# A chunked state-space scan whose value products are turned round, with growth rows broadcast from memory

### What is the reference?

```
h_t = exp(dt_t * a) * h_{t-1} + dt_t * x_t B_t^T
y_t = h_t C_t
y   = y + D * x
out = rmsnorm(y * silu(z)) @ w_ssd_o
```

```
y[t] = sum_{s<=t} (B_s . C_t) exp(cum_t - cum_s) dt_s x_s  +  exp(cum_t) * (C_t . state)  +  D * x[t]
state = exp(cum_end) * state + sum_s exp(cum_end - cum_s) dt_s x_s B_s^T
```

### Which lines change?

The value products swap their operands: x is stationary (64 columns, one head) and the decayed table moves, so a head's result has its 64 channels on partitions, two heads to a PSUM tile. The state's product is turned round in the same way, in four products of 128 columns. The growth exp(cum), before a table with one column for each head and position on partitions, is now taken from the transposed cum as rows, stored to memory, and loaded for each step as a broadcast over 64 partitions, twice, into one buffer (256 KB; 12 of 16 steps). The turn of y and the semaphores for it go. VectorE takes everything in at once, and adds to yx in the same step.

```diff
     def act_d(self, act):
...
-        act.activation(self.ec[:], self.cum[:], ACT.Exp)
+        act.activation(self.e[:, PROMPT], self.cumt[:], ACT.Exp).then_inc(self.grown, 1)
...
+        act.wait_ge(self.grown, 1)
+        act.dma_start(self.d["ec_rows"].rearrange("k (h i) -> h k i", h=SSD_HEADS),
+                      self.e[:, PROMPT].rearrange("h (k i) -> h k i", k=TT)).then_inc(self.rows_stored, 16)
...
-        y = s.over("sc_y", [P, HPG, HEAD_P], F32, y_at)
+        grown = s.over("sc_grown", [P, XC, P], F32, y_at)
...
+            def load_grown(v):
+                g, k, _ = where(v)
+                rows = d["ec_rows"][k:k + 1, g * HPG * P:(g + 1) * HPG * P].rearrange("a (j u i) -> a u j i", u=2, i=P)
+                for u in range(2):
+                    sp.dma_start(grown[u * HEAD_P:(u + 1) * HEAD_P], rows[:, u].broadcast_to([HEAD_P, XC, P])).then_inc(
+                        grown_landed, 16)
...
             for v in range(STEPS):
...
                 if v + TT < STEPS:
                     sp.wait_ge(stored[v % TT], 16 * (v // TT + 1))
                     sp.dma_start(ring[:, v % TT], of_state("ssd_state", v + TT)).then_inc(landed[v % TT], 16)
+                following_v = v + 1 if (v + 1) % TT else v + 2
+                if v % TT and following_v < STEPS:
+                    sp.wait_ge(gained, v + 1)
+                    load_grown(following_v)
...
-            def turn_y(v):
-                pe.wait_ge(y_done, v + 1)
-                for j in range(XC):
-                    mm = pe.transpose(pt[:, j, :], y[:, 2 * j:2 * j + 2, :].rearrange("p a b -> p (a b)"),
-                                      c["ident"][:])
-                mm.then_inc(turned, 1)
...
                 if k:
-                    mm = pe.matmul(pyo[:].rearrange("p a b -> p (a b)"), xbct[:, DI + GROUPS + g, pos], state[:, g],
-                                   start=True, stop=True)
+                    for j in range(XC):
+                        mm = pe.matmul(pyo[:, j, :], state[:, g, j * P:(j + 1) * P], xbct[:, DI + GROUPS + g, pos],
+                                       start=True, stop=True)
                 mm.then_inc(carried, 1)
...
                 for e in range(HPG):
-                    mm = pe.matmul(pyd[:, e, :], m[:, v % 2, e, :], xt[:, v % 2, e, :], start=True, stop=True)
+                    half = slice(e % 2 * HEAD_P, (e % 2 + 1) * HEAD_P)
+                    mm = pe.matmul(pyd[half, e // 2, :], xt[:, v % 2, e, :], m[:, v % 2, e, :], start=True, stop=True)
                 mm.then_inc(multiplied, 1)
...
-            def add_dx(v):
-                dve.wait_ge(turned, v + 1)
-                dve.wait_ge(weighed_d, v + 1)
-                dve.tensor_tensor(yx[:, v % 2], yx[:, v % 2], pt, ALU.add).then_inc(gained, 1)
-
             def take_in(v):
 
                 g, k, _ = where(v)
-                dve.wait_ge(multiplied, v + 1)
                 st = state[:, g].rearrange("p (a b) -> p a b", a=HPG)
+                dve.wait_ge(carried, v + 1)
                 if k:
-                    o(dve.tensor_tensor(y[:], pyo[:], of_heads(ec, v), ALU.mult))
-                    o.settle()
-                    dve.tensor_tensor(y[:], y[:], pyd[:], ALU.add).then_inc(y_done, 1)
+                    dve.wait_ge(grown_landed, 32 * grown_by(v))
+                    o(dve.tensor_tensor(grown[:], grown[:], pyo[:], ALU.mult))
                     dve.wait_ge(scaled, g * (TT - 1) + k)
                     dve.tensor_tensor(st, st, pst[:], ALU.add).then_inc(state_done, 1)
+                    dve.wait_ge(weighed_d, v + 1)
+                    o.settle()
+                    o(dve.tensor_tensor(yx[:, v % 2], yx[:, v % 2], grown[:], ALU.add))
+                    o.settle()
                 else:
-                    dve.tensor_copy(y[:], pyd[:]).then_inc(y_done, 1)
                     dve.tensor_copy(st, pst[:]).then_inc(state_done, 1)
+                    dve.wait_ge(weighed_d, v + 1)
+                dve.wait_ge(multiplied, v + 1)
+                dve.tensor_tensor(yx[:, v % 2], yx[:, v % 2], pyd[:], ALU.add).then_inc(gained, 1)
...
                     step(v)
-                    add_dx(v - 1)
                     read_state(v)
```

More of the change, by code:

```diff
@@ L474, in _ @@
             w.begun = False
-            sp.wait_ge(steps.rows_stored, 16)
+            sp.wait_ge(steps.rows_stored, 32)
             for v in range(FIRST_ROWS):
@@ L661, with __init__ @@
 class StepSizes:
-    def __init__(self, s, d, c, dt_raw, ec, wend, cdec, log_dt_cum, dtr, dxs, scratch, pct, pex):
+    def __init__(self, s, d, c, dt_raw, wend, cdec, log_dt_cum, dtr, dxs, scratch, pct, pex):
         H = SSD_HEADS
         self.d, self.c, self.dt_raw, self.dxs = d, c, dt_raw, dxs
-        self.ec, self.wend, self.cdec, self.log_dt_cum, self.dtr = ec, wend, cdec, log_dt_cum, dtr
+        self.wend, self.cdec, self.log_dt_cum, self.dtr = wend, cdec, log_dt_cum, dtr
         self.t, self.ab, self.e, self.sq, self.p, self.dts, self.dta = (
@@ L681, in __init__ @@
         self.pct, self.pex = pct, pex
-        self.dve_order, self.act_order, self.pe_order, self.ready, self.exped, self.expand_landed, self.rows_stored = (
-            s.sem("dt_" + n) for n in ("dve", "act", "pe", "ready", "exped", "expand_landed", "rows_stored"))
+        self.dve_order, self.act_order, self.pe_order, self.ready, self.exped, self.expand_landed, self.rows_stored, self.grown = (
+            s.sem("dt_" + n) for n in ("dve", "act", "pe", "ready", "exped", "expand_landed", "rows_stored", "grown"))
         self.expand = scratch
@@ L786, in pe_sums, with scan @@
         mm.then_inc(self.pe_order, 1)
-def scan(nc, d, c, xbct, zt, dxs, ec, wend, cdec, log_dt_cum, scratch, y_at, seg, ring_at, following, conv_stored, rows_landed, masked, spare):
+def scan(nc, d, c, xbct, zt, dxs, wend, cdec, log_dt_cum, scratch, y_at, seg, ring_at, following, conv_stored, rows_landed, masked, spare):
     W = HPG * HEAD_P
@@ L825, in scan @@
         px = s.ps("sc_px", [P, HPG, HEAD_P])
-        pyd = s.ps("sc_pyd", [P, HPG, HEAD_P])
-        pyo = s.ps("sc_pyo", [P, HPG, HEAD_P])
+        pyd = s.ps("sc_pyd", [P, XC, P])
+        pyo = s.ps("sc_pyo", [P, XC, P])
         pst = s.ps("sc_pst", [P, HPG, HEAD_P])
@@ L830, in scan @@
         xb = s.ps("sc_xb", [P, 2, 4, STATE])
-        pt = pyd[:].rearrange("p a b -> p (a b)").rearrange("p (j n) -> p j n", j=XC)
         exped, fronted, taken, ready, mixed_up = (s.sem("sc_" + x) for x in (
             "exped", "fronted", "taken", "ready", "mixed_up"))
[L835 to L838, removed]
+        carried, multiplied, scaled, state_done = (s.sem("sc_" + x) for x in (
+            "carried", "multiplied", "scaled", "state_done"))
+        grown_landed, weighed_d, gained, gated, weighed, dve_order = (s.sem("sc_" + x) for x in (
+            "grown_landed", "weighed_d", "gained", "gated", "weighed", "dve"))
         diag_ready, on_rows, outer, stepped, read_out = (s.sem("sc_" + x) for x in (
@@ L848, in slot_of, with grown_by @@
             return (v + AHEAD // 2) % AHEAD
+        def grown_by(v):
+            return v - v // TT
         def where(v):
@@ L871, in _ @@
                 sp.dma_start(ring[:, v], of_state("ssd_state", v)).then_inc(landed[v], 16)
+                if v == 0:
+                    load_grown(1)
             for v in range(STEPS):
@@ L994, in _ @@
                 if v:
-                    turn_y(v - 1)
                     pe.wait_ge(state_done, v)
@@ L1012, in _ @@
                     rows_of_sample(v + 1)
-            turn_y(STEPS - 1)
         @block.scalar
@@ L1151, in _ @@
                 take_in(v)
-            add_dx(STEPS - 1)
             dve.wait_ge(sample_x, 2)
@@ L3226, in build_layer @@
                 dt_raw = s.sb("dt_raw", [SSD_HEADS, COLS])
-                ec, wend, cdec, log_dt_cum, dtr = (s.sb("t_" + n, [P, TT, SSD_HEADS]) for n in (
-                    "ec", "wend", "cdec", "log_dt_cum", "dtr"))
+                wend, cdec, log_dt_cum, dtr = (s.sb("t_" + n, [P, TT, SSD_HEADS]) for n in (
+                    "wend", "cdec", "log_dt_cum", "dtr"))
                 dxs = s.sb("dxs", [P, DI, 2, DEC])
@@ L3232, in build_layer @@
                     stored = project_ssd(nc, d, c, tiles_of_c, h, zt, xbct, tails, conv_s, dt_raw, gates_raw, w,
-                                (ec, wend, cdec, log_dt_cum, dtr, dxs),
+                                (wend, cdec, log_dt_cum, dtr, dxs),
                                 mixed[0:SSD_HEADS].rearrange("p a b -> p (a b)")[:, D_INNER:2 * D_INNER], seg, rows_landed, masked)
-                scan(nc, d, c, xbct, zt, dxs, ec, wend, cdec, log_dt_cum, mixed, dt_at, seg, ring_at, w_ssd_merge, stored, rows_landed, masked, r)
+                scan(nc, d, c, xbct, zt, dxs, wend, cdec, log_dt_cum, mixed, dt_at, seg, ring_at, w_ssd_merge, stored, rows_landed, masked, r)
             merge_ssd(nc, d, c, zt, r, h, mixed, w_ssd_merge, w_qk)
@@ L3486, in build_program @@
```

(1 more changed line is left out.)

### What does the profiler show before the change?

One profiled execution on the slowest core, in us unless ns is written; L12 is line 12 of the kernel. 1 busy time (PEld: TensorE's weight loads), 2 busy tenths in 40 slices (PEclk: granted clock), 3 DMA queues, 4 the chain that ended last, 5 costly groups with the idle time before them and its releaser, 6 DMA issues. The chain is left out here.

```text
span 1739.0 us, 33511 instructions
## 1 busy us (share of the span) xinstructions
PE 1634.0 (94%) x12964; PEld 1485.1 (85%) x12964; DVE 962.3 (55%) x1526; ACT 701.4 (40%) x1401; POOL 682.9 (39%) x376
## 2 busy tenths in 40 slices
PE   6999998887999999979998999999999999999999
PEld 5999996556899998546666899988799999999999
DVE  4577676997511463167773355533164688888200
ACT  4333336886511431245554324334323444444221
POOL 2334345985444333034444340012243444444443
PEclk9999998988999999979999999999999999999999
DMA  4222334552223554123003325445323222222233
GB/s 141 86 80 89 96 109 167 204 190 105 78 92 95 187 158 128 53 83 137 1 1 94 138 86 182 170 139 209 150 96 136 85 97 85 96 87 91 85 95 117
DMA packets 62845, 196.33 MB, mean 113 GB/s; under 512 B 7748, under 2 KB 20548, under 8 KB 59332
## 3 DMA queue, kind: packets, MB, share of 16 engines
q1 hardware_dynamic: 61444, 192.97, 33.2%
q10 hardware_dynamic: 1312, 2.14, 0.4%
HBM read 173.95 MB, written 22.14 MB: 113 GB/s over the span
## 5 line engine op out<-in xcount | busy, mean ns | idle before, releaser
L271 POOL TENSOR_TENSOR mm_ring<-mm_raw,mm_ring 128x1024 fp32r<-128x1024 f32 x153 | 376.1, 2459 | 689.7 <-ACT mm_ring L244 550.5
L244 ACT CAST mm_ring<-mm_raw 128x1024 fp32r<-128x1024 f32 x160 | 167.8, 1049 | 489.4 <-PE up_pp L283 229.1
L283 PE MATMUL up_pp<-h,mm_ring 128*128 128x260 f32 x2112 | 254.6, 283 | 2.6 <-DVE h L3087 2.0
L283 PEld LDWEIGHTS up_pp<-h,mm_ring 128*128 128x128 f32 x2112 | 254.0, 188 | 3.0 <-issue 3.0
L283 PE MATMUL ssd_pp<-h,ssd_ring 128*128 128x260 f32 x1872 | 227.6, 284 | 3.0 <-POOL ssd_ring L271 3.0
L283 PEld LDWEIGHTS ssd_pp<-h,ssd_ring 128*128 128x128 f32 x1872 | 227.0, 190 | 3.2 <-issue 3.2
L271 POOL TENSOR_TENSOR ssd_ring<-mixed,ssd_ring 128x1024 fp32r<-128x1024 f32 x41 | 99.4, 2425 | 166.3 <-ACT ssd_ring L244 150.4
L283 PE MATMUL up_pp<-act_t,mm_ring 128*128 128x260 f32 x1056 | 127.2, 282 | 2.6 <-POOL mm_ring L271 2.6
L283 PEld LDWEIGHTS up_pp<-act_t,mm_ring 128*128 128x128 f32 x1056 | 127.0, 188 | 2.8 <-issue 2.8
L283 PE MATMUL nq_pp<-h,mm_ring 128*128 128x260 f32 x960 | 119.9, 285 | 1.5 <-DVE nq_swapped L1410 1.5
L283 PEld LDWEIGHTS nq_pp<-h,mm_ring 128*128 128x128 f32 x960 | 117.1, 188 | 2.4 <-DVE nq_swapped L1410 1.7
(11 more groups left out here) (416 smaller groups left out, 2862.3 us busy)
## 6 DMA issues: line engine op xcount, KB each, us to landing
mm_raw<-in_w_up SPq DMA_DIRECT2D x44, 512.0 KB, 3.7
mixed<-in_w_ssd SPq DMA_DIRECT2D x41, 512.0 KB, 3.5
mem_ring<-in_mem_kv SPq DMA_DIRECT2D x16, 1024.0 KB, 5.7
mm_raw<-in_w_ssd_merge SPq DMA_DIRECT2D x24, 512.0 KB, 3.5
mm_raw<-in_w_mkv_qm SPq DMA_DIRECT2D x24, 512.0 KB, 3.6
mm_raw<-in_w_qk SPq DMA_DIRECT2D x20, 512.0 KB, 4.3
sc_seg<-cum_rows SPq DMA_DIRECT2D x16, 512.0 KB, 4.7
mixed<-in_ssd_state SPq DMA_DIRECT2D x16, 512.0 KB, 3.9
```

The costliest lines, as they stand in the source:

```text
L244: act.copy(self.ring[:, b % 2, 0], self.raw[:, b % 2]).then_inc(self.high, 1)
L271: pool.tensor_tensor(self.ring[:, u, 1], self.raw[:, u], self.ring[:, u, 0].bitcast(F32), ALU.subtract).then_inc(self.low, 1)
L283: last = pe.matmul(out(n), self.ring[:, b % 2, wn, k], x[:, xn, chunk + k, part], start=start and k == 0 and wn + xn == 0, stop=stop and k ...
```

### How fast was the old version?

| | before |
|---|---|
| median of 3 runs | 1747.71 us (1745.85 to 1749.52) |
| the profiled execution, own time | 1740.93 us |
| span of its profile | 1739.0 us |
| busy share of the span: PE, PEld | 94%, 85% |
| busy share: DVE, ACT, POOL | 55%, 40%, 39% |
| stretch from 286 to 410 us (the scan): PE, DVE, ACT, POOL busy | 101.97, 116.91, 101.25, 109.35 of 124.00 us |
| DMA share in that stretch | 0.51, 182 GB/s |

### What happened to the run time?

Run time went up by 0.68%.

| | before | after |
|---|---|---|
| median, 6 runs each | 1747.53 us (1745.85 to 1749.52) | 1760.13 us (1754.19 to 1763.09) |
| ratio, 95% interval | | 1.0068 (1.0051 to 1.0085) |
| the profiled execution, own time; span | 1740.93; 1739.0 us | 1759.82; 1758.0 us |
| the scan: first value product to the end of the last add into yx | 287.6 to 409.9, 122.3 us | 289.1 to 426.8, 137.7 us |

The kernel became slower by 0.68%, 11.9 us by the ratio. The two profiled executions are 18.9 us apart: 15.4 of it is the scan, and 3.5 lies in stages that the change does not touch. The scan holds the loss.

The account below looks back on a forecast made before the run. VectorE was taken to bound the scan, with GpSimd nearly as full. 10.8 us more for the adds, less 2.4 and about 1 saved, gave net 7.4 and 1755 us, range 1744 to 1768; slower 0.66, same 0.21, faster 0.13.

Parts of the forecast that it names:

- The add waits for GpSimd's running operation: Scan, twelve carried steps: the add to yx with both operands in SBUF waits 0.9 us each, 10.8 us more.
- The add finds GpSimd between operations: Strongest rival, scan: in most steps no wait, twelve steps stay at 7.74 us, 3.4 us saved, 1744 us.
- The growth rows: Scan, loads into one buffer: some 5 us until needed against 4.7 us to landing; a miss would add.
- What the change saves: Scan: 4 x 0.6 = 2.4 us less in steps without a carried state, about 1 less at the end.
- TensorE's chain: Scan: TensorE gets no longer chain; products with 64 stationary columns take 71 ns each in the attention.

### Why was the prediction right, and the term it undersized?

The kernel was forecast at 1755 us, slower, and came out at 1760.13, slower by 0.68%. The main cause is two waits that the change put on the vector engine, which already bounded the scan: an add with both operands in SBUF that stands behind GpSimd's operations, 9.3 us, and growth rows that are issued late, 7.3 us. With the product kept in PSUM, so that the add does not wait, the kernel was still 0.54% slower than before; with a second buffer for the rows alone 0.34%. With both done it was level with the kernel before (1.0006, 0.9996 to 1.0016), and with the product in PSUM and the rows' load moved ahead in the queue, one buffer as in the change, it was 0.17% faster (0.03 to 0.30%).

*The add waits for GpSimd's running operation: right, in mechanism and size.* The forecast was 0.9 us in each of 12 steps, 10.8 us. The twelve adds took 17.5 us where 0.68 each would be 8.2, so 9.3 us. The single waits run from 0.1 to 1.4 us, so the 0.9 is a mean and not what a step shows. In the step read, GpSimd's product ended at 336.91 and the add at 337.45, 0.54 us behind it, and eleven of the twelve adds end so. With the growth product kept in PSUM the same add took 679 ns. The add from which the forecast drew the rule shows the same in the kernel before: 21 of the 22 at L3109 run beside a GpSimd operation and take 2.47 us, and the one that does not takes 0.70. The Trainium skill, SBUF — State Buffer, section "Who interferes with whom", says that a vector instruction with two SBUF inputs contends with a GpSimd instruction that reads SBUF, and its section "SBUF: two separate sides" that whichever starts first has the shared ports for the whole instruction and the other is fully blocked. The trace agrees: 2.02 us beside a running GpSimd operation against 0.68, and GpSimd's mask operation 1.54 us against 1.09 when it came second.

*The add finds GpSimd between operations (the strongest way the other way): it happened once.* Of the twelve adds only the last, after GpSimd's work on the scan's tables was done, took 0.68 us.

*The growth rows: the term put at nothing.* The forecast set about 5 us until the rows are needed against 4.7 us to landing, called a miss something that would add, and put nothing in the sum. Six of the twelve loads were late, 7.3 us in all. Neither size was far off: in those six steps the rows were wanted 5.3 us after the add for which the load waits, and both halves had landed 4.6 to 5.6 us after the first was issued. What was missing is that the load did not leave when its buffer was free, but 0.8 to 2.4 us later, because the queue stood in another wait: 71.7 us in the scan for the stores of sample states, 33.4 before the change. Those stores now leave right behind three loads and take a median of 6.2 us to land, 2.7 before; that the one makes the other was not tested. With the load moved ahead of that wait, and the product in PSUM, it left 0.03 us after the add, both halves landed within 4.0 us, and the rows' wait went from 10.9 us to nothing. The Trainium skill, DMA: Bandwidth & Descriptors, section "Anatomy of one DMA — SWDGE (gpsimd) path", says that DMA engines do not wait on semaphores and that such a wait happens on the issuing sequencer before dispatch. The trace agrees for SyncE's queue: in nine steps the rows' load is issued 0.4 us behind the reload that waits for the store.

*What the change saves: smaller than forecast.* The forecast was 2.4 us for the four steps without a carried state and about 1 at the end. In the kernel without either wait (product in PSUM, rows' load moved ahead) the scan is 1.8 us shorter than before (122.3 to 120.5). From one add into yx to the next, the three steps without a carried state that lie between two adds took 6.66 us each, against 7.0, 9.2 and 7.6 before, so 3.9 us less. Most of that is not the operation saved. In the two long steps of before, products of TensorE ran at the lower of its two levels, 1.2 of 2.4 GHz; in the longest one the value products took 3.62 us instead of 2.00, and the vector engine waited 0.8 us for them and 1.2 for a tile that ScalarE makes from the next products. Only some 0.35 us a step, not 0.6, is left if 7.0 is taken as the undisturbed step. The eleven carried steps took 7.85 us against 7.73, 1.3 us more. One cause is seen in the timeline: the add that was dropped from between the sample state's step and its read had covered the step's last 0.1 us, on which the read waits. The first and the last step together took 0.8 us more; at the end the vector engine got there 1.8 us ahead of GpSimd's scaling of the state and waited for it, 0.6 before.

*The sum.* The changed kernel's scan is 17.2 us longer than that of the kernel without either wait: 9.3 for the adds, 7.3 for the rows, 0.6 unexplained. Less the 1.8 saved, that is the 15.4 us between the profiles. The forecast's net was 7.4: the adds were put 1.5 too high, the savings 1.6 too high, and the rows at nothing instead of 7.3; with the 0.6 that makes 15.4. The total grew by 11.9 us and so came nearer to the forecast than the scan did; that is luck, since outside the scan single profiles differ by several us that the change does not explain.

*TensorE's chain: right.* The 16 instructions of a step's value products took 1.09 us with 64 stationary columns, 2.00 before with 128, both at the full clock, and the vector engine never waited for TensorE in the scan. Nor is TensorE's lower granted clock in the scan, 0.80 against 0.93, the cause of the loss: with a second buffer for the rows the scan was 7.0 us shorter at 0.81.

### What carries over to other kernels?

Where GpSimd is busy most of a stage, as here (113 of 140 us), let an element-wise operation of VectorE there read at most one operand from SBUF; a product that comes out of PSUM can go back into its bank rather than over its SBUF operand. A new load's slack is counted from when the issuing queue reaches it, not from when its buffer is free, so see what the queue waits for at that place. Two costs on one engine can hide each other: taken away alone they gave back 5.8 and 7.0 us of the scan, together 16.5, so try them together as well.

### What did the runs show of the hardware that was not expected?

A blocked vector operation shows no idle time in the profile: its duration holds the wait (2.02 us for an operation that takes 0.68 alone, with 0.0 in the idle column), so a contended operation is found by comparing the mean of equal shapes and not in the idle column.

TensorE's mean granted clock in the scan fell from 0.93 to 0.80, that is, more of the scan was at the lower of its two levels, 1.2 of 2.4 GHz; products that take 1.12 us at the full clock took 2.08 in such stretches. No vector operation waited for them. The share of the scan in which TensorE works does not tell the two apart: it was 94.0 us of 139.5 at a clock of 0.80, and 82.8 of 124.0 at 0.93 in the kernel with the product in PSUM and two buffers, 67% in both. What differs is the long pauses: eight of 2.2 to 2.6 us, with neither a product nor a weight load, in the changed kernel, against three of 2.6 us in each of the two kernels with no wait left (0.93 and 0.89) and none over 1.9 us before.
